# Local layer's queries by seven block products per stream, and sixteen column sums of the third layer made in the first

## What was changed

The query projection of one stream is a 2 by 2 block product: two token tiles (even, odd) by two output panels of 512 columns, over two halves of the contraction. It is made by seven half-depth products instead of eight; sums of tokens and of weights are made by VectorE ahead, and the banks that gather several results are copied by ScalarE between products. Keys and values stay as they are, two groups of them first. The gate products reuse the token sums. Sixteen column sums of layer 2 (its gate part) move from layer 1 to layer 0, with their panels: nine in a run of thirteen in `latent_qkv`, four behind its value evictions, three in the attention.

```diff
+WINDOW_ORDER = (0, 2, 1, 3, 4)
+
+
 def column_plan(layer):
 
-    own = [(0, n) for n in range(8, 12)] if layer == 0 else []
-    order = list(range(8, 12)) + list(range(8))
-    return own + ([(layer + 1, n) for n in order] if layer + 1 < DEPTH else [])
+    gates, rest = list(range(8, 12)), list(range(8))
+    if layer == 0:
+        return [(0, n) for n in gates] + [(1, n) for n in gates + rest] + [(2, n) for n in gates]
+    if layer == 1:
+        return [(2, n) for n in rest]
+    return [(layer + 1, n) for n in gates + rest] if layer + 1 < DEPTH else []
 
 
 def streams_of(layer, n):
...
             if self.first_steps[panel] == self.at:
                 dve.wait_ge(*m.loaded(panel))
             dve.wait_ge(self.summed.sem, self.summed.total)
+            whole, at = (m.mod, first + c) if first < 2 * KD else (m.mod_gates[layer % 2], first + c - 2 * KD)
             last = m.nc.vector.scalar_tensor_tensor(out=m.product[:], in0=m.slot(panel)[:, c * D:(c + 1) * D], scalar=1.0,
                                                     in1=m.cond_rows[:, s, :], op0=ALU.mult, op1=ALU.mult,
-                                                    accum_out=m.mod[:, s, first + c:first + c + 1])
+                                                    accum_out=whole[:, s, at:at + 1])
             last.then_inc(self.summed.sem, self.summed.one())
             self.at += 1
...
                     h, s = units[u]
                     b, first = u % BUFS, keys(s)[0] * P
-                    if columns and u >= 2 and s == 0:
+                    if columns and (u >= 2 and s == 0 or u in (3, 7, 11)):
                         columns.some(dve, 1)
...
                 if columns:
-                    for i in ((9, 10), (11,), ())[n]:
+                    for i in ((9, 10), (11, 12, 13), (14,))[n]:
                         columns.refill(sp, i)
 
...
                     d += 1
                 if columns:
-                    columns.some(dve, (8, 4)[n])
+                    columns.some(dve, (8, 13)[n])
             for s, g in turns:
                 dve.wait_ge(d_ready.sem, d_ready.at(d + 1))
...
                         .then_inc(d_read.sem, d_read.one())
                     d += 1
+                    if columns and half:
+                        columns.some(dve, 1)
 
...
+    panels = m.take(5, *[f"b_in.{n}" for n in WINDOW_ORDER])
+    q_panels, kv_panel = (panels[0], panels[2]), panels[1]
+    FIRST, SECOND, THIRD, FOURTH, FIFTH, SIXTH, SEVENTH = range(1, 8)
+    C11, C12, C21, C22 = (0, 0), (0, 1), (1, 0), (1, 1)
     with ExitStack() as own, m.step() as block:
...
+        steps = [("kv", 0), ("kv", 1), (0, FIRST), (1, FIRST), (0, SECOND), (1, SECOND), (0, SIXTH), (0, FIFTH), ("kv", 2),
+                 (0, SEVENTH), (0, THIRD), ("kv", 3), (0, FOURTH), (1, SIXTH), (1, FIFTH), (1, SEVENTH), (1, THIRD), (1, FOURTH)]
+        reads = [(0, C11), (1, C11), ("kv", 0), ("kv", 1), ("kv", 2), (0, C22), (0, C12), ("kv", 3), (0, C21), (1, C22), (1, C12)]
+        copies = [(0, FIRST), (1, FIRST), (0, SIXTH), (0, FIFTH), (1, SIXTH), (1, FIFTH)]
+        sums = [("weight", 1), (0, 3), (0, 1), ("weight", 2), (0, 2), ("weight", 3), (0, 4), ("weight", 4), (1, 3), (1, 1), (1, 2), (1, 4)]
+        made = lambda step: ready.at(steps.index(step) + 1)
+        read_at = lambda of: read.at(reads.index(of) + 1)
+        copied_at = lambda of: copied.at(copies.index(of) + 1)
+        sum_at = lambda of: summed.at(sums.index(of) + 1)
+        kv_bank = lambda t: ps[t % 2]
+        middle, low, high = (ps[2], ps[3]), (ps[6], ps[7]), (ps[4], ps[5])
+        kept = {step: m.gT[:, 4 * step[0] + {FIRST: 0, FIFTH: 1, SIXTH: 2}[step[1]], :] for step in copies}
+        by_k = lambda x: x.rearrange("p (k c) -> p k c", k=4)
+        sum_blocks = {1: qT[:, 0].rearrange("p h n -> p (h n)"), 2: qT[:, 1].rearrange("p h n -> p (h n)"),
+                      4: kT[:].rearrange("p h n -> p (h n)")}
+        weights = lambda n, high_half: m.slot(q_panels[n])[:, high_half * 2048:(high_half + 1) * 2048]
+        raw = lambda s, odd, high_half: m.hT[:, 4 * high_half:4 * high_half + 4, (2 * s + odd) * P:(2 * s + odd + 1) * P]
+        third_rows = m.gT[:].rearrange("p (a b) n -> p a b n", b=4)[:, :, 3, :].rearrange("p a (k s n) -> p a k s n", k=2, s=2)
+        in_four = lambda x: x[:].rearrange("p (a k s n) -> p a k s n", a=2, k=2, s=2)
+        tokens = {2: in_four(second_tokens), 3: third_rows, 4: in_four(fourth_tokens)}
         turned, turned_read = m.sig("qT_in_psum"), m.sig("qT_read")
...
-            for n in range(3):
-                columns.refill(sp, 3 * n)
-                columns.refill(sp, 3 * n + 1)
-                sp.wait_ge(ready.sem, ready.at(groups.index((n, NT - 1)) + 1))
-                m.load_next(sp, panels[n])
-                if n < 2:
-                    columns.refill(sp, 3 * n + 2)
-            columns.refill(sp, 8)
-            columns.refill(sp, 9)
+            sp.wait_ge(ready.sem, made((1, SECOND)))
+            sp.wait_ge(summed.sem, sum_at(("weight", 4)))
+            m.load_next(sp, panels[0])
+            columns.refill(sp, 0)
+            sp.wait_ge(ready.sem, made(("kv", 3)))
+            m.load_next(sp, panels[1])
+            columns.refill(sp, 1)
+            sp.wait_ge(ready.sem, made((1, THIRD)))
+            m.load_next(sp, panels[2])
+            for n in range(2, 6):
+                columns.refill(sp, n)
             sp.wait_ge(gates.summed.sem, gates.sum_at((4, 3)))
             sp.wait_ge(gates.ready.sem, gates.product(3, gates.SECOND))
             m.load_next(sp, panels[3])
@@ -2657,19 +2699,61 @@
 
         @block.tensor
         def _(pe):
-            for g, (n, t) in enumerate(groups):
-                i = panels[n]
-                if t == 0:
-                    pe.wait_ge(*m.loaded(i))
-                if g == 2:
+            def keys_and_values(t):
+                m.tile_of_hT(pe, t)
+                if t >= 2:
+                    pe.wait_ge(read.sem, read_at(("kv", t - 2)))
+                for k in range(KD):
+                    last = nc.tensor.matmul(kv_bank(t)[:, :], m.hT[:, k, t * P:(t + 1) * P],
+                                            m.slot(kv_panel)[:, k * 512:(k + 1) * 512], start=k == 0, stop=k == KD - 1)
+                last.then_inc(ready.sem, ready.one())
+
+            def product(bank, token_block, weight_block, opens):
+                for k in range(4):
+                    last = nc.tensor.matmul(bank[:, :], token_block(k), by_k(weight_block)[:, k, :], start=opens and k == 0,
+                                            stop=k == 3, skip_group_check=not opens)
+                last.then_inc(ready.sem, ready.one())
+
+            def queries(s, step):
+                token = lambda i: lambda k: tokens[i][:, k // 2, k % 2, s, :]
+                plain = lambda odd, high_half: lambda k: raw(s, odd, high_half)[:, k, :]
+                if step == FIRST:
+                    m.tile_of_hT(pe, 2 * s)
+                    product(middle[s], plain(0, 0), weights(0, 0), True)
+                elif step == SECOND:
+                    m.tile_of_hT(pe, 2)
+                    product(low[s], plain(0, 1), weights(0, 1), True)
+                elif step == SIXTH:
+                    pe.wait_ge(summed.sem, max(sum_at((s, 2)), sum_at(("weight", 2))))
+                    pe.wait_ge(copied.sem, copied_at((s, FIRST)))
+                    product(middle[s], token(2), sum_blocks[2], False)
+                elif step == FIFTH:
+                    m.tile_of_hT(pe, 3)
+                    product(high[s], plain(1, 0), sum_blocks[1], True)
+                elif step == SEVENTH:
+                    pe.wait_ge(summed.sem, max(sum_at((s, 3)), sum_at(("weight", 3))))
+                    pe.wait_ge(copied.sem, copied_at((s, SIXTH)))
+                    product(middle[s], token(3), weights(1, 0), False)
+                elif step == THIRD:
+                    pe.wait_ge(summed.sem, sum_at((s, 4)))
+                    pe.wait_ge(copied.sem, copied_at((s, FIFTH)))
+                    product(high[s], token(4), weights(1, 1), False)
+                else:
+                    pe.wait_ge(summed.sem, sum_at(("weight", 4)))
+                    pe.wait_ge(read.sem, read_at((s, C22)))
+                    product(middle[s], plain(1, 1), sum_blocks[4], False)
+
+            pe.wait_ge(*m.loaded(kv_panel))
+            for step in steps:
+                if step == (0, FIRST):
                     m.last_tile(pe)
-                m.tile_of_hT(pe, t)
-                if g >= 4:
-                    pe.wait_ge(read.sem, read.at(g - 3))
-                for k in range(KD):
-                    last = nc.tensor.matmul(ps[g % 4][:, :], m.hT[:, k, t * P:(t + 1) * P],
-                                            m.slot(i)[:, k * 512:(k + 1) * 512], start=k == 0, stop=k == KD - 1)
-                last.then_inc(ready.sem, ready.one())
+                    for i in q_panels:
+                        pe.wait_ge(*m.loaded(i))
```

(173 more changed lines are left out.)

## The computation

```python
for layer in range(DEPTH):
    mx = cond_x @ w_mod[layer] + b_mod[layer]
    mc = cond_c @ w_mod[layer] + b_mod[layer]
    shift_x, scale_x, gate_x = jnp.split(mx[:, None, :], 3, axis=-1)
    ...
def swa_mixer(hx, hc, w_in, sink, w_out, with_ctx_out):
    ...
    def project(h):
        m = h.shape[1]
        q, k, v, gate = jnp.split(h @ w_in, [B_WIDTH, B_WIDTH + B_KVW, B_WIDTH + 2 * B_KVW], axis=-1)
        ...
    q_x, k_x, v_x, gate_x = project(hx)
    q_c, k_c, v_c, gate_c = project(hc)
    q_x = apply_rope(q_x, cos[:, None, None, :], sin[:, None, None, :])
    k_x = apply_rope(k_x, cos[:, None, :], sin[:, None, :])
```

## The kernel as it stood

| what | value |
|---|---|
| time, median of 3 runs | 1808.99 us (1806.65 to 1809.08) |
| the profiled execution's own time | 1806.83 us |
| its span | 1804.9 us |
| PE busy | 1758.0 us, 97% |
| DVE busy | 992.7 us, 55% |
| column sums (L432) | 152, 189.4 us, mean 1246 ns |
| products of the local layer's inputs (L2670) | 192 records, 82.7 us, mean 592 ns, overlapping |

### One profiled run, no edit

One profiled execution on the slowest core, in us unless ns is written; L12 is line 12 of the kernel. 1 busy time (PEld: TensorE's weight loads), 2 busy tenths in 40 slices (PEclk: granted clock), 3 DMA queues, 4 the chain that ended last, 5 costly groups with the idle time before them and its releaser, 6 DMA issues.

```text
span 1804.9 us, 20444 instructions
## 1 busy us (share of the span) xinstructions
PE 1758.0 (97%) x7613; PEld 1051.9 (58%) x7613; DVE 992.7 (55%) x2319; ACT 459.4 (25%) x1117; POOL 81.2 (4%) x94
## 2 busy tenths in 40 slices
PE   6999999999999999999999999999999999999997
PEld 3685564448654888773447845789754434344432
DVE  4886568787888888879975343378540001000001
ACT  2221342203762333312123332124021111111111
POOL 0000000000001000006500000000010000000000
PEclk9999999999999999999999999999999999999999
DMA  9546103362203253430223510443659999999994
GB/s 401 220 165 220 69 25 109 113 239 88 94 1 140 91 191 114 162 127 14 76 77 111 187 47 33 183 187 141 273 231 430 427 428 428 427 427 428 428 428 167
DMA packets 31841, 367.72 MB, mean 204 GB/s; under 512 B 3723, under 2 KB 3836, under 8 KB 6524
## 3 DMA queue, kind: packets, MB, share of 16 engines
q1 hardware_dynamic: 31740, 366.36, 51.0%
HBM read 365.26 MB, written 1.09 MB: 203 GB/s over the span
## 4 chain that ended last, share of the span: by engine, by line
PE 52%; DVE 5%; issue 1%; POOL 0%; ACT 0%; DVEq 0%; POOLq 0%; ACTq 0%
PE bank L4309 12%; PE bank L4352 6%; PE bank L1631 4%; PE bank L4330 3%; PE bank L4284 3%; PE bank L1258 2%; PE bank L3557 2%; PE bank L2264 2%; PE bank L2080 2%; PE bank L4113 2%; PE bank L1760 1%; PE bank L3304 1%; PE bank L1782 1%; PE bank L2503 1%; PE bank L3933 1%
## 5 line engine op out<-in xcount | busy, mean ns | idle before, releaser
L432 DVE SCALAR_TENSOR_TENSOR product<-slot,cond_rows 128x1024 f32<-128x1024 f32 x152 | 189.4, 1246 | 19.4 <-DMA slot<-panels_dram 13.7
L4394 DVE SCALAR_TENSOR_TENSOR hT<-hT,bank 128x512 f32<-128x512 f32 x16 | 11.0, 687 | 259.6 <-ACT hT L4429 259.6
L4352 PE MATMUL bank<-slot,hT 128*64 128x512 f32 x256 | 92.1, 595 | 0.0
L4309 PE MATMUL bank<-slot,scratch 128*64 128x512 f32 x256 | 90.6, 592 | 0.0
L2670 PE MATMUL bank<-slot,hT 128*128 128x512 f32 x192 | 82.7, 592 | 0.0
L4352 PE MATMUL bank<-late_slots,hT 128*64 128x512 f32 x208 | 70.8, 595 | 1.0 <-ACT hT L4433 1.0
L4309 PE MATMUL bank<-late_slots,scratch 128*64 128x512 f32 x208 | 69.9, 592 | 0.0
L2670 PEld LDWEIGHTS bank<-slot,hT 128*128 128x128 f32 x192 | 36.4, 190 | 45.4 <-issue 45.4
L2264 PE MATMUL bank<-slot,hT 128*128 128x320 f32 (+1 forms) x192 | 62.4, 486 | 0.0
L4396 DVE SCALAR_TENSOR_TENSOR hT<-hT,bank 128x512 f32<-128x512 f32 x16 | 11.0, 688 | 89.9 <-PE bank L4309 89.9
L4309 PEld LDWEIGHTS bank<-slot,scratch 128*64 128x64 f32 x256 | 28.7, 137 | 45.4 <-issue 45.4
(11 more groups left out here) (573 smaller groups left out, 3654.1 us busy)
## 6 DMA issues: line engine op xcount, KB each, us to landing
slot<-panels_dram SPq DMA_DIRECT2D x91, 2048.0 KB, 10.1
late_slots<-panels_dram SPq DMA_DIRECT2D x40, 2048.0 KB, 20.2
slot<-panels_dram SPq DMA_DIRECT2D x40, 1024.0 KB, 5.1
branch_slot<-panels_dram SPq DMA_DIRECT2D x9, 2048.0 KB, 23.1
slot<-panels_dram SPq DMA_DIRECT2D x4, 1536.0 KB, 6.8
mod_slot<-panels_dram SPq DMA_DIRECT2D x4, 1024.0 KB, 9.2
mod_slot<-panels_dram SPq DMA_DIRECT2D x2, 2048.0 KB, 22.8
gate_rows_all<-gate_rows_dram SPq DMA_DIRECT2D x4, 1024.0 KB, 4.6
```

The costliest lines, as they stand in the source:

```text
L432: last = m.nc.vector.scalar_tensor_tensor(out=m.product[:], in0=m.slot(panel)[:, c * D:(c + 1) * D], scalar=1.0, in1=m.cond_rows[:, s, :], ...
L4309: last = nc.tensor.matmul(ps[6 + kind][a * SLOTS:(a + 1) * SLOTS, :], xs[pair // 2 % 2][k // 4][:, k % 4, (pair % 2 * 2 + a) * SLOTS: (pai ...
L4352: last = nc.tensor.matmul(ps[4 + n][a * SLOTS:(a + 1) * SLOTS, :], hid_part(hidT, c)[:, a * SLOTS:(a + 1) * SLOTS], m.slot(expert_panel(pa ...
```

## Forecast, written ahead of the run

The local layer's input stretch was taken as bound by TensorE (84.00 us busy of 84). The terms -7.0 + 3.0 + 0.7 + 0.7 = -2.6 us gave 1806.4 us, with a range of 1801.5 to 1811.

## On the chip

The kernel now needs 0.53% more time.

The changed kernel takes 1817.96 us (median of 4 runs, 1816.91 to 1819.32), the kernel before 1808.77: slower, with a ratio of 1.0053 (95% interval 1.0037 to 1.0069), or about 9.2 us. The profiled executions are 10.1 us apart in span, 1815.0 against 1804.9.

The account below looks back on a forecast made before the run.

Parts of the forecast that it names:

- Step 1: Local layer's input stretch: eight query products fewer, at 0.875 us each, spare TensorE 7.0 us.
- Step 2: Local layer: VectorE gains an estimated 15 us of sums, loses 20 us of column sums, so should keep up.
- Step 3: First layer: run of thirteen column sums frees VectorE at 186 us; TensorE waits 3 us for the bank.
- Step 5: Later column sums behind the local inputs cost 0.7 us; three more sums in the first layer's attention cost 0.7 us.
- Step 6: Behind the change: nothing absorbs the gain; expert transfers wait for TensorE's slots, so they move with it.
- The strongest other side named: First and local layers: late panels and products waiting for query sums, 10 us together, giving 1812 us; slower had chance 0.18.

## Afterwards

### Why the change made the kernel slower, and where the prediction failed

The forecast was 1806.4 us, a gain of 2.6 us: seven block products save TensorE 7.0 us in the local layer, a longer run of column sums in the first layer costs 3.0 us, and later column sums 1.4 us. Measured were 1817.96 us, 9.2 us more than the kernel before.

**The main cause.** The products were saved, but two new waits of TensorE for VectorE cost more than they gave, and each came with a stretch at the lower of the clock's two levels (a granted clock of 0.50, 1.2 GHz). In the profile of the changed kernel: 4.1 us in the first layer and 6.5 us in the local layer, then 1.8 us (value groups of 15.70 us instead of 13.90) and 1.5 us (last query product of 5.11 us instead of 3.60). That is 13.9 us against 7.0 saved. Taking each away on the chip gave it back: with the gate panel's transfer issued ahead of the column panel's refill the kernel took 1811.2 us, with four sums left out of the run 1810.7 us, and with both 1803.6 us, which is below the kernel before (1808.2 us in that set). Of the profiles' 10.1 us, 13.9 - 7.0 = 6.9 are these terms. Another 2.3 us came between the convolution's start and layer 3: 1.4 at a fall of the clock near 770 us and 0.9 at 793 us, where TensorE waits 0.65 us for VectorE, which waits 1.54 us for a panel (0.24 in the kernel before). The same place costs 0.9 us with four sums left out, 0.7 with both edits, 0.3 with the gate panel first alone, and nothing in the kernel before with a longer run; why that panel is late was not traced. The rest, 0.9 us, is spread over the stages; 0.5 of it came ahead of anything that was changed.

**Step 1, the products: right.** Eight products of 0.875 us were to save 7.0 us of TensorE's time. From the local inputs to the local scores the kernel before takes 126.5 us, the changed kernel with the gate panel's transfer put first 119.7 us: 6.8 us less.

**Step 2, "VectorE should keep up" in the local layer: the step that failed.** It was argued from busy time, 15 us of sums added and 20 us of column sums removed, and no wait was put into the sum for this layer. The busy time was about right (VectorE was busy 58.9 of 85.5 us), but it does not tell when a bank is freed. VectorE runs in order, and in its order a wait for the gate weights stood ahead of the reading of a bank that the last query product needs. The weights came at 400.4 us. The queue that issues transfers runs in order too: the refill of a column panel stood ahead of the gate panel, and could go only when VectorE had made its fourth column sum, at 389 us, while the gate panel's slot was free at 381. In the kernel before the layer's fourth column sum had ended at 345 us. With sixteen of them moved away, and the seven products' own sums made first, it came 44 us later (6.5 of them the shift of the whole stage): fewer column sums made the transfer behind them later. Exchanging the two issues brought VectorE's wait of 9.7 us to nothing and TensorE's 6.5 us with it, and no work was moved. The Trainium skill ("Trainium Architecture — The Big Picture", section "Inside one NeuronCore") says that each engine has its own instruction stream and program counter and meets the others only at semaphores; the trace agrees, with a transfer that could have gone at 381 us issued at 389.7 because an unrelated wait came first.

**Step 3, the longer run in the first layer: mechanism right, size short.** Predicted was that VectorE is free at 186 us and TensorE waits 3.0 us for the first value bank. It was free at 187.45 and TensorE waited 4.1 us; the run had 1.57 us of waiting for a column panel in it, which the prediction had named as a risk but not put in the sum. Without that the wait would have been about 2.5 us (an estimate, 4.1 - 1.57), so the 3.0 was a little high for the run alone. In the kernel before, with its own run lengthened by nine sums and no new panel, the wait was 3.0 us; that it is just the predicted number is partly luck, as its repeated sums stood further apart and added 0.6 us.

**Step 4, a term that was missing: the clock.** The sum counted waits at their length. The kernel before shows a granted clock of 1.00 all through these stretches. With its run of column sums lengthened, a wait of 3.0 us in its first layer was followed by value groups of 17.05 us. In the kernel with the gate panel issued first a wait of 3.9 us was followed by 16.56 us, and in the changed kernel one of 4.1 us by 15.70, each instead of 13.90: 1.8 to 3.2 us lost on top, so that such a wait cost about one and a half to two times its length. The kernel before with the lengthened run took 7.9 us more in all; in its profile 6.2 of them are this wait and the slow groups behind it. The Trainium skill ("TensorE: Matmul & The Clock Gate", section "What's actually happening") says that a monitor sets the clock by how busy TensorE has been recently. By that rule, the trace agrees: the granted clock is 0.68 in the 4 us that hold the end of the wait of 4.1 us, and 1.00 again from 196 us.

**Step 5, the small terms.** Three more column sums in the first layer's attention were to cost 0.7 us and cost nothing: that stage is 120.8 us in the kernel before and in all kernels with the change. For later column sums 0.7 us were allowed; between the local scores and the convolution all four kernels with the change take 0.6 to 0.7 us more than before (165.2 or 165.3 against 164.6), and the one without the change, with the lengthened run, does not. In the profiles it is one place, early in the attention, where a matmul group of the gate products now waits 0.4 us for ScalarE. That the column sums are the reason was not tested alone.

**Step 6, the shift carried to the end: right.** The experts stage takes 443.1 us before and 442.4 after. Its transfers wait for TensorE's slots and came later with it. On the way there the shift did not shrink either, but grew by the 2.3 us told above.

**The strongest other side named came nearer in its direction than in its mechanism:** the panels of the longer run come late one after another, and the local layer's products wait at its start for the query sums, 10 us together, giving 1812 us. The panels cost 1.57 us, no product waited at the start (TensorE works without a gap from 324.5 to 398.5 us), and the wait came at the last query product, for a gate panel. Being slower at all was given 0.18, where the order of issues in the diff could have been followed transfer by transfer. This side too had no term for the clock.

**What stays open.** The falls of the clock far from the change. Near 770 us the changed kernel and the kernel before have the same idle time of 2.16 us ahead of the same products, but only one has the slow ones (TensorE's timeline, the changed kernel, then the kernel before):

```profile
772.73 3.35 PE L1265 MATMUL bank<-gT,slot 128*128 128x256 f32 x8 [2.16 <-DVE scratch L1319]
775.88 2.23 PE L1265 MATMUL bank<-short,slot 128*128 128x256 f32 x8
```

```profile
764.26 1.97 PE L1258 MATMUL bank<-gT,slot 128*128 128x256 f32 x8 [2.16 <-DVE scratch L1312]
766.06 1.89 PE L1258 MATMUL bank<-short,slot 128*128 128x256 f32 x8
```

The fall was there in the changed kernel and in those with one of the edits, and not in the one with both, nor in the kernel before with the lengthened run; its code is the same in all. That would fit a clock whose looks fall by chance on an idle time or beside it, but it is not shown: no run set that phase on purpose. The Trainium skill ("TensorE: Matmul & The Clock Gate", section "What's actually happening") says of the monitor's window that it is "free-running — it doesn't reset when your kernel starts". How much of the medians' 9.2 us such falls make was not isolated. The mean granted clock of the runs says that they are part of it: the profiled execution, with both far falls, has 0.994, and the other three of the changed kernel have 0.992 and 0.993, so they had at least as large a share at the lower level; the 25 of the kernel before have 0.995 to 0.998.

### What to carry to other kernels

When work is moved or taken away, follow the issue order of the transfer queue with new times: an issue behind a wait for the consumer of another stream inherits that consumer's schedule, and less work of the consumer can make it later. Do not judge from an engine's busy share whether it "keeps up": look at which wait stands ahead of the operation that frees the bank. And in a kernel in which TensorE is busy 97% of the time, count a new wait of some 3 to 6 us with the slow stretch behind it, here 1.5 to 3.2 us more.

### What the runs showed of the hardware

- A lower granted clock did not always cost time. The changed kernel's fall at 1340 to 1350 us (0.83 over 10 us) cost nothing: from layer 3's scores to the experts it takes 271.7 us, just as before, and the kernel with four column sums left out 271.9 with a fall of the same size. With the gate panel first, and with both edits, such a fall went with 1.7 and 1.9 us more (273.4 and 273.6 us). The traces tell them apart by where the fall lands. In the changed kernel the slow products stand right ahead of a wait for VectorE and only use it up (TensorE's timeline, the changed kernel, then the kernel before):

```profile
1342.96 4.52 PE L4315 MATMUL bank<-hT,gate_rows_all 128*128 128x256 f32 x12
1347.51 0.41 PE L4291 MATMUL bank<-chosen,x_tok 128*128 128x32 f32 x2
```

```profile
1332.20 2.84 PE L4157 MATMUL bank<-hT,gate_rows_all 128*128 128x256 f32 x12
1336.74 0.41 PE L4133 MATMUL bank<-chosen,x_tok 128*128 128x32 f32 x2 [1.71 <-DVE chosen L4060]
```

  With the gate panel first, and with both edits, the wait is there in full (1.7 and 2.0 us) and the fall comes behind it, on products with no idle time after them that could take it up.
- The time lost behind a wait does not grow with the wait: 3.15 us behind 3.0, 2.66 behind 3.9, 1.8 behind 4.1, and 1.5 and 1.6 behind 6.5 and 5.3 us (last query product, 5.11 and 5.20 instead of 3.60). What it follows is how long TensorE works at the lower level: 6.2, 5.2, 3.4, 2.9 and 3.1 us in the same order, and the loss is half of it within 0.1 us. A part of the low stretch can lie in the wait itself and then costs nothing, 3.9 us of it at the wait of 6.5 us. The first two (the kernel before with the lengthened run, then the gate panel first):

```profile
188.80:194.80 6.00, 6.00 (x7) 2.46 (x8) 2.37 (x4) 0.00 (x0) 0.00 (x0) 0.50 0.00 0
190.10:195.20 5.10, 5.10 (x6) 2.18 (x7) 2.42 (x4) 0.00 (x0) 0.00 (x0) 0.50 0.16 67
```

- Busy time of TensorE hid the saving: 1758.0 us before, 1758.4 us after, with 16 records fewer, since the slow stretches lengthen the rest. With both edits, and one far fall left, it was 1753.3 us: 4.7 of the 7.0 us in view. The positions of the stages show it in full where no wait stands in the local layer: 119.7 us against 126.5.
